# Expert weights on two DMA queues: w_down slabs issued by GpSimd, gate and up slabs by SyncE

**Profile.** How to read it: one execution, slowest core, us unless ns; L and a number is a source line. 1 busy time by engine, 2 the same in 40 slices (tenths; PEclk the granted TensorE clock), 3 DMA queues, 4 the chain that set the end, 5 groups by cost and what they waited for, 6 DMA issues and landing times.

```text
span 725.3 us, 7291 instructions
## 1 busy us (share of the span) xinstructions
PE 653.8 (90%) x3060; PEld 352.5 (49%) x3060; DVE 226.0 (31%) x367; ACT 142.7 (20%) x214; POOL 18.7 (3%) x16
## 2 busy tenths in 40 slices
PE   5999999999998998999899999898887989898692
PEld 4887889887775542333343333343222434332231
DVE  2644537355556411302311401511210231040024
ACT  3563435344442002001000100100100100010024
POOL 0000000010103000000000000000000000000002
PEclk9999999999999999999999999999999999999995
DMA  9999751156858399999999999999999999999983
GB/s 314 300 351 302 287 175 58 63 206 230 325 191 319 109 381 423 384 388 396 422 416 381 422 421 378 423 422 413 395 422 418 410 420 422 408 419 422 413 324 118
DMA packets 61076, 244.63 MB, mean 337 GB/s; under 512 B 7280, under 2 KB 9584, under 8 KB 44528
## 3 DMA queue, kind: packets, MB, share of 16 engines
q1 hardware_dynamic: 60368, 243.86, 85.8%
q10 hardware_dynamic: 672, 0.26, 0.2%
HBM read 242.01 MB, written 2.10 MB: 337 GB/s over the span
## 4 chain that ended last, share of the span: by engine, by line
PE 69%; DMA 12%; SPq 8%; DVE 5%; ACT 3%; issue 1%; ACTq 0%; DVEq 0%
PE bank L620 19%; PE bank L648 14%; DMA slot<-in_w_up 11%; SPq L378 8%; PE bank L433 8%; PE bank L435 8%; PE bank L434 8%; PE bank L664 3%; PE bank L587 2%; PE bank L665 2%; PE bank L589 1%; PE bank L504 1%; PE bank L513 1%; DVE xs L1271 1%; DMA gmix<-in_g_mix 1%
## 5 line engine op out<-in xcount | busy, mean ns | idle before, releaser
L620 PE MATMUL bank<-slot,picked 128*64 128x512 f32 x1024 | 227.0, 595 | 18.3 <-DMA slot<-in_w_up 10.3
L620 PEld LDWEIGHTS bank<-slot,picked 128*64 128x64 f32 x1024 | 74.1, 137 | 160.4 <-issue 159.7
L648 PE MATMUL bank<-slot,act_cols 128*64 128x512 f32 x512 | 118.8, 612 | 4.3 <-ACT act_cols L924 3.4
L1066 DVE TENSOR_TENSOR w_lo<-slot,w_hi 128x1024 fp32r<-128x1024 f32 x64 | 80.9, 1266 | 94.1 <-ACT w_hi L828 93.8
L433 PE MATMUL bank<-w_hi,tr_hi 128*128 128x512 f32 x256 | 101.9, 398 | 1.2 <-DVE w_lo L1066 1.2
L435 PE MATMUL bank<-w_hi,tr_lo 128*128 128x512 f32 x256 | 100.3, 392 | 0.0
L434 PE MATMUL bank<-w_lo,tr_hi 128*128 128x512 f32 x256 | 100.0, 391 | 0.0
L828 ACT CAST w_hi<-slot 128x1024 fp32r<-128x1024 f32 x64 | 67.0, 1048 | 94.6 <-PE bank L435 94.6
L648 PEld LDWEIGHTS bank<-slot,act_cols 128*64 128x64 f32 x512 | 35.2, 139 | 73.4 <-issue 64.4
L1260 DVE SCALAR_TENSOR_TENSOR act_rows<-bank,slot_scale,silu 128x512 f32<-128x512 f32 x8 | 6.0, 750 | 191.2 <-ACT silu L920 191.2
L433 PEld LDWEIGHTS bank<-w_hi,tr_hi 128*128 128x128 f32 x256 | 48.2, 188 | 16.4 <-DVE w_lo L1066 3.5
(11 more groups left out here) (131 smaller groups left out, 344.3 us busy)
## 6 DMA issues: line engine op xcount, KB each, us to landing
slot<-in_w_gate SPq DMA_DIRECT2D x64, 1024.0 KB, 21.6
slot<-in_w_up SPq DMA_DIRECT2D x64, 1024.0 KB, 20.9
slot<-in_w_down SPq DMA_DIRECT2D x64, 1024.0 KB, 19.7
slot<-in_w_out SPq DMA_DIRECT2D x16, 1024.0 KB, 5.1
slot<-in_w_in SPq DMA_DIRECT2D x15, 1024.0 KB, 11.9
xs<-in_x SPq DMA_DIRECT2D x4, 512.0 KB, 9.4
out_y<-slot SPq DMA_DIRECT2D x4, 512.0 KB, 3.7
slot<-in_w_in SPq DMA_DIRECT2D x2, 512.0 KB, 7.6
```

The source lines that it names most:

```text
L620: last = nc.tensor.matmul(bank[which][e * CAP:(e + 1) * CAP, :], picked[:, kk, at:at + CAP], slot[slabs[e]][:, k * BLK:(k + 1) * BLK], sta ...
L648: last = nc.tensor.matmul(bank[2 + 2 * half + n][e * CAP:(e + 1) * CAP, :], act_cols[:, c, e * CAP:(e + 1) * CAP], slot[s][:, at:at + BLK] ...
L1066: nc.vector.tensor_tensor(w_lo[:, h], slot[j % MIX_SLOTS][:, h * HALF:(h + 1) * HALF], w_hi[:, h].bitcast(f32), ALU.subtract).then_inc(lo_ ...
```

**Old kernel.**

| | before |
|---|---|
| median of 3 runs | 728.36 us |
| profiled execution, its own time | 727.15 us |
| span of that execution | 725.3 us |
| TensorE busy | 653.8 us (90%) |
| VectorE, ScalarE, GpSimd busy | 226.0, 142.7, 18.7 us |
| bytes moved, mean rate | 244.63 MB, 337 GB/s |
| mean granted TensorE clock | 0.982 |
| slab from issue to landing, median: w_gate, w_up, w_down | 21.6, 20.9, 19.7 us |
| TensorE idle for w_up, w_gate, w_down slabs, in all | 10.3, 8.0, 0.9 us |

**Task.**

```python
def _hier_moe(h, ...):
    ...
    w_pair = p_g * jax.nn.softmax(top_v, axis=-1)
    expert_ids = g_idx * EXPERTS_PER_GROUP + top_i
    combine = jnp.sum(jax.nn.one_hot(expert_ids, N_EXPERTS) * w_pair[..., None], axis=1)
    a = jnp.einsum('nd,edf->nef', hf, w_gate)          # w_gate, w_up: (16, 2048, 512)
    v = jnp.einsum('nd,edf->nef', hf, w_up)
    act = jax.nn.silu(a) * v * combine[:, :, None]
    return jnp.einsum('nef,efd->nd', act, w_down)      # w_down: (16, 512, 2048)

def reference(x, ...):
    h = _rmsnorm(x, g_mix)
    mixed = ...                        # from h @ w_in
    x = x + jnp.dot(mixed, w_out)
    x = x + _hier_moe(_rmsnorm(x, g_ffn), ...)
    return _rmsnorm(x, g_final)
```

**Modification.** The eight w_down slabs of each pair leave SyncE's loop and are issued by GpSimd, behind its 8 subtractions, in the same order and into the same slots. They count on semaphores of their own (`slot_soft`), and the counts that TensorE waits for follow. The slots and the layout of the slabs are unchanged.

```diff
+        slot_soft = [sem(f"slot_soft{i}") for i in range(SLOTS)]
...
+        soft = [j % PAIR_SLABS >= 4 * NB for j in range(SLABS)]
+        same_queue = [sum(slab_slot[i] == slab_slot[j] and soft[i] == soft[j] for i in range(j)) for j in range(SLABS)]
+        by_sync = [sum(slab_slot[j] == s and not soft[j] for j in range(SLABS)) for s in range(SLOTS)]
...
             for j in range(SLABS):
                 pair, k = divmod(j, PAIR_SLABS)
+                if k >= 4 * NB:
+                    continue
                 s = slab_slot[j]
                 if slab_turn[j]:
                     sp.wait_ge(slot_free[s], slab_turn[j])
...
-                        pe.wait_ge(slot_full[slabs[e]], LOADED[slabs[e]] + 16 * (slab_turn[j] + 1))
+                        pe.wait_ge(slot_full[slabs[e]], LOADED[slabs[e]] + 16 * (same_queue[j] + 1))
...
-                    pe.wait_ge(slot_full[s], LOADED[s] + 16 * (slab_turn[j] + 1))
+                    pe.wait_ge(slot_soft[s], 16 * (same_queue[j] + 1))
...
+            for j in range(SLABS):
+                pair, k = divmod(j, PAIR_SLABS)
+                if k < 4 * NB:
+                    continue
+                s = slab_slot[j]
+                pool.wait_ge(slot_free[s], slab_turn[j])
+                pool.dma_start(slab_place(s, k), slab_source(pair, k)).then_inc(slot_soft[s], 16)
 
             pool.wait_ge(rounds_ready, 1)
```

More of the change, by code:

```diff
@@ L304, in build, with slab_source, slab_place @@
         block = ctx.enter_context(nc.Block())
+        def slab_source(pair, k):
+            if k < 4 * NB:
+                return (gate_v, up_v)[k % 4 // 2][bass.ds(pair, 1), k // 4, k % 2].rearrange("q p m -> p (q m)")
+            return down_v[bass.ds(pair, 1), (k - 4 * NB) // FC, k % FC].rearrange("q p e m -> p (q e) m")
+        def slab_place(s, k):
+            return slot[s][:] if k < 4 * NB else slot[s][:].rearrange("p (e m) -> p e m", e=2)
         @block.sync
@@ L771, in more_turn @@
                                 pe.wait_ge(slot_full[slabs[e]], turn * (16 * LAPS) + LOADED[slabs[e]]
-                                           + 16 * (spent[slabs[e]] + j // MORE_SLOTS + 1))
+                                           + 16 * (by_sync[slabs[e]] + j // MORE_SLOTS + 1))
                             gate_up_rows(i, which, g, slabs)
@@ L783, in more_turn @@
                             pe.wait_ge(slot_full[s], turn * (16 * LAPS) + LOADED[s]
-                                       + 16 * (spent[s] + j // MORE_SLOTS + 1))
+                                       + 16 * (by_sync[s] + j // MORE_SLOTS + 1))
                             down_rows(half, c, s)
```

**After the run.** The kernel now needs 3.5% more time.

The change made the kernel slower: 751.45 us (median of 4 runs, 749.24 to 758.96) against 727.95 us for the kernel before (median of 4 runs, one more than the 728.36 us above rests on), a ratio of 1.0349 with a 95% interval of 1.0318 to 1.0380. The profiled execution took 752.41 us, with a span of 750.6 us where the kernel before had 725.3.

What follows compares the result with a forecast made beforehand. The prediction took the expert stage to be bound by its DMA transfers, at 387 to 417 GB/s. To 728 us it added 13 us for the late last w_up slab and nothing else: 741 us, 726 to 760 in 8 cases of 10.

Steps and rivals of the forecast that it cites:

- the 13 us: After the last pair: about two thirds of 8 x 2.5 = 20 us, by which the last w_up slab would land later.
- Issuing from a second engine takes nothing off the bytes, so no gain there: Expert stage: SyncE's issues hold 8% of the chain, but the DMA engines behind them are full already; no gain expected.
- What moves is the order: Expert stage: with two queues, a pair's eight w_down slabs share the engines with gate and up slabs needed before them.
- In the middle of the stage the disorder is mostly paid back: Middle of the expert stage: w_down slabs lie ready when TensorE comes, DMA engines have had no rest; no loss added.
- the holes with all slots full: Second queue's cost when all slots hold later slabs: put at nothing in the likeliest case, left to the range.
- The last w_up slab lands 13 us later, and nothing is left to pay it back with: End of the expert stage: w_down slabs get in ahead of the last w_up slab, which delays the end by 13 us.
- A second queue that filled the windows below 417 GB/s would give 720 us: Rival, 250 to 450 us: filling 7.7 us of transfer without disturbing the tail gives about 720; faster by over 1%: 0.14.

**Why the prediction was right in its direction and short in its size.**

The prediction was 741 us, in a range of 726 to 760; the kernel took 751.45 us. It loses 23.5 us to the kernel before (751.45 - 727.95), where 13 were forecast. The range held, but in good part by luck: the 13 us were reckoned for the last pair, which adds nothing to this result, and the loss came from the middle of the stage, which the prediction had put at nothing.

**The main cause.** With two queues both loaded, w_down slabs got a third of the rate while TensorE needed nothing else. In the trace, SyncE's queue, with the next pair's gate and up slabs in pieces of 8 KB, moved 5.49 MB in 20 us, and GpSimd's queue, with w_down in pieces of 4 KB, 2.89 MB, with as many packets. Three times a w_down slab took 35 to 50 us from issue to landing, and TensorE waited 32.5 us for w_down in all, where it had waited 0.9. Each stall costs twice more: the granted clock fell from 1.00 to 0.72 in such a stretch of 20 us, and the slots filled with slabs that weren't wanted yet, so that the DMA share then fell to 0.72. Three changes of the kernel show this. With the next pair's first gate slabs held until w_down had landed, the waits for w_down were gone, but only 4 us came back (747.26 us), for reasons given below. With the pieces of both queues made equal, at 4 KB, the two had 215 and 194 GB/s, the wait for w_down fell to 1.3 us, and two queues cost 7.7 us over one (743.41 against 735.68), where they had cost 23.5. With the last pair's w_down slabs alone given back to SyncE, the kernel took 753.62 us, so the whole loss was made before the last pair.

**Issuing from a second engine takes nothing off the bytes, so no gain there.** Right. SyncE's issues were 8% of the chain of waits before and none of it after, and the kernel was no faster for it. The Trainium skill says so too, page "DMA: Bandwidth & Descriptors", section "Issuing engines are not separate DMA queues": transfers from any engine run on the same 16 DMA engines and interleave, and a second issuer saves only time on the sequencer. The trace agrees, with 66% and 36% of the same engines' time used by the two queues in one stretch.

**What moves is the order.** Right. With all expert slabs but the first 16 on GpSimd's queue, in order, the kernel took 733.50 us, 0.7% over the kernel before. So the software queue by itself costs about 5 us here, 0.3% to 1.0%.

**In the middle of the stage the disorder is mostly paid back, as the w_down slabs then lie ready and the DMA engines have had no rest.** This is the step that failed. It looked only at w_down slabs getting in ahead of gate and up slabs of their own pair. The same sharing also puts the next pair's gate slabs ahead of w_down, and at 275 to 144 GB/s, since pieces of 8 KB meet pieces of 4 KB. The w_down slabs didn't lie ready (32.5 us of waiting) and the DMA engines did rest: from 250 to 650 us they moved 386 GB/s and not 407, which is 21 us of transfer. The prediction named the holes with all slots full and put them at nothing.

**The last w_up slab lands 13 us later, and nothing is left to pay it back with.** Right as a mechanism, but no part of this result. With only the last pair's w_down slabs on GpSimd the kernel took 740.66 us against 726.35, 14.3 more, and its last w_up slab landed 10.5 us later. In the changed kernel that slab is never waited for: TensorE is so late from the middle that it runs the last pair's 128 gate and up products in one go. Without the stalls the term is back: with the next pair's gate slabs held behind w_down, TensorE waited for no w_down slab, the last w_up slab landed 18.8 us late, and the span grew by the same 18.8 us (747.26 us, median). About half of that, 9 us, was rate (398 GB/s from 250 to 650 us and not 407); the rest is near the 10.5 us that the last pair cost alone. So taking away one of the two disorders brings out the other, and the two don't add.

**A second queue that filled the windows below 417 GB/s would give 720 us.** It didn't fill them: the four windows from 250 to 450 us had 392, 393, 388 and 419 GB/s, a mean of 398, where 398, 387, 405 and 414 had been, a mean of 401.

**What stays open.** With the order fenced on both sides by waits for landings, two queues took 746.44 us and one queue 732.19. In those two runs the rate was 391 and 401 GB/s, and the difference lay where w_down was loaded (324 and 375 GB/s from 440 to 460 us). So more than half of the loss, some 14 us, can come back by another way when the order is nearly restored. What is lost at the hand-over from one queue to the other wasn't isolated. Nor was the share of the clock in the loss measured by itself: TensorE's busy time grew by 10.1 us beside 13.3 us more of idle time for slabs, but no run changed the clock alone.

**What to carry to other kernels.**

When a ring of buffers is filled near the full DMA rate, the order of landing is worth more than the ease of issuing: keep what one consumer reads in turn on one queue, and count, for each queue, what it may put ahead of the other, on both sides of each hand-over. If two queues must share the engines, look at the size of the pieces each of them sends, for here the queue with pieces of 8 KB took two thirds of the rate and that with 4 KB one third. And before a delay at the end of a kernel is added to a sum, ask whether the consumer will still be waiting there.

**What the runs showed of the hardware.**

- Two loaded queues were served by the number of packets and not by bytes: 751 to 750 packets with 5.49 to 2.89 MB in 20 us when pieces were 8 KB and 4 KB; 1007 to 1114 packets with 3.87 to 4.30 MB when all were 4 KB.
- The software queue alone reaches the rate of the other: 407 GB/s from 250 to 650 us with the expert slabs on it, as with SyncE's queue. A w_down issue kept GpSimd busy for 0.72 us; these issues hold 0% of the chain of waits.
- Pieces of 4 KB instead of 8 KB for gate and up cost 1% on one queue (735.68 us, ratio 1.0108), about 7 us (728.89 before it), not the 27 us that had been reckoned at most.
- In the 20 us in which TensorE idled 2.7 to 3.6 us between groups of 8 products, the granted clock was 0.72 on average; eight products of 128x512 took 3.4 to 3.7 us there, 0.43 to 0.46 each, where 22 had taken 4.9 ahead of it, 0.22 each.
